# A two-layer diffusion backbone on one core: folded hi and lo operand in the last feed-forward block, interleaved merge units, bias rows read from PSUM

## Chip, cores, metric

One NeuronCore of a Trainium2 chip runs the whole program in one launch. The metric is the device time of the execution in microseconds (us), as the median of several runs. Engines: TensorE (PE; its weight loads are PEld), VectorE (DVE), ScalarE (ACT), GpSimd (POOL), SyncE (SP, which issues the weight loads from HBM).

## What is computed

Two layers act on 256 latent tokens and 256 context tokens of width 1024. Each layer is a half-step SwiGLU feed-forward, a token mixer with three branches that are merged by sigmoid gates and projected by `w_o`, and a second half-step SwiGLU feed-forward, each behind an RMS norm with a modulation (shift, scale and gate columns computed from the conditioning vector). In the second layer the mixer's output and the second feed-forward are needed for the latent tokens only.

```python
def swiglu(u, w_in, w_out):
    a, g = jnp.split(u @ w_in, 2, axis=-1)
    return (jax.nn.silu(g) * a) @ w_out
...
    for l in range(DEPTH):
        x = x + 0.5 * mx[2] * swiglu(modulate(rms_norm(x, norm_ffn1[l]), mx[0], mx[1]), ffn1_w_in[l], ffn1_w_out[l])
        yx, yh = token_mixer(ux, uh, w_in[l], ...)
        x = x + mx[5] * yx
        x = x + 0.5 * mx[8] * swiglu(modulate(rms_norm(x, norm_ffn2[l]), mx[6], mx[7]), ffn2_w_in[l], ffn2_w_out[l])
    return rms_norm(x, final_norm)
```

All inputs are float32. The feed-forward width is 2816, 22 chunks of 128.

## The kernel before

**Data.** Activations lie transposed: `x[128, 8, 512]` has 8 chunks of 128 channels, with the latent tokens in columns 0 to 255 and the context tokens behind. Every operand of a projection is held as a rounded part and a remainder, `u_hi` and `u_lo` (`h_hi`/`h_lo` for the hidden activations, `mg_hi`/`mg_lo` for the merged branches), all fp32r. A product is three matmuls into one PSUM bank (`three_of`, L1285 to L1288): `w_hi` x hi, `w_hi` x lo, `w_lo` x hi. Layer 1's mixer output and second feed-forward run on 256 columns, everything ahead of them on 512.

**Weights.** A unit is a block of up to 8 slices of 128 x 128 (8 in an input unit, 6 and 5 in the two units of an output chunk). Four ring slots hold units. For each, SP loads `w_raw` once POOL is done with the slot (`load`, L395), ACT rounds it to `w_hi` once PE has used the slot (`hi`, L521), POOL subtracts (`lo`, L489) in two instructions, after each of which PE may start on that part, and PE multiplies (`products`). The order is written out by hand on each engine: `Phase` only numbers the units, and ACT's roundings stand between its other work at fixed places.

**Feed-forward** (`ffn` on each engine). Two halves of 11 hidden chunks. A step computes the up and the gate unit of a hidden chunk in banks 2b and 2b + 1; ACT's `silu` (L624) takes the gate, DVE's `hidden` (L996) multiplies, casts to `h_hi` and subtracts to `h_lo`. On ACT the two roundings for the next step stand ahead of the Silu of a step. Then 8 output chunks, each of two units in bank 4 or 5; DVE's `update` (L978) adds the bank, scaled by the gate column, to `x`. In the second half ACT squares the updated chunk (`square_at`, L539) and DVE adds the square; for the very last norm DVE also scales the chunk (L1059). In that half the roundings for the output chunk after next stand behind the square.

**Norm and first products.** Ahead of a block's first two units the squares must be summed. PE starts them early on `x` scaled by `colA` (`first_scaled`, `first_split`), works out the mean square after slice 1 and spreads the reciprocal root after slice 4 (`pair`, `mean_square`, `spread`), and DVE and ACT then make the true `u_hi` and `u_lo` chunk by chunk (`norm`), which step 1 uses slice by slice.

**Merge** (`wo` in each engine's block). The gate loop ends with DVE's `mg_hi` and `mg_lo` of the last chunk (L1241, L1243). PE then runs 8 units one after the other, in banks 2 and 3 in turn; only unit 0 waits for the merged slices one by one. DVE makes the columns of the next norm and then updates, adds squares and splits for each chunk; ACT rounds two units ahead, squares and scales.

**Start.** PE transposes the bias rows into bank 6, DVE copies them to `vec` in SBUF, and `columns_norm` (L868) adds them to the modulation columns (L876, L877) and applies the norm's gain (L878), for the first norm in two calls of four chunks.

## Time and profile before

| | us |
|---|---|
| median of 3 runs | 2023.06 |
| lowest and highest run | 2020.56, 2025.05 |
| the profiled execution's own time | 2022.01 |
| its span, first to last instruction | 2020.2 |
| PE busy, share of the span | 1962.2, 97% |
| POOL, DVE, ACT busy | 1006.0, 773.1, 655.2 |

The span is what the trace's clock covers, from 0 to 2020.2 us; the time of the execution has 1.8 us around it. Shown durations of matmuls overlap, as they are pipelined, so the distance of two starts is what one costs. In a row of the timeline the bracket at the end gives the idle time of that engine before the row and what ended it.

### The profile page before, as it was taken

Reading aid. Unit: us, or ns where it says so; the run is one execution under the profiler, and the core shown is the slowest. Engines: PE = TensorE matmul, PEld = TensorE weight load, DVE = VectorE, ACT = ScalarE, POOL = GpSimd, SP = SyncE. Lnnn points to the kernel's source line nnn. Section 1 sums busy time; section 2 is a strip of 40 time slices with the busy share of each in tenths; the row PEclk is TensorE's granted clock in tenths of the full one; section 3 lists DMA queues with packets and bytes.
Section 4 is the critical chain, followed back from the end, with each engine's and each line's share of the span. In section 5 each row is a group of like instructions: output and inputs, shape, how many; then the busy total and the mean of one; then the engine's idle time right before and its main releaser. Section 6 shows DMA issues by size and latency. Waiting matters only on the chain.

```text
span 2020.2 us, 29286 instructions
## 1 busy us (share of the span) xinstructions
PE 1962.2 (97%) x10550; PEld 1609.4 (80%) x10550; DVE 773.1 (38%) x1278; ACT 655.2 (32%) x1031; POOL 1006.0 (50%) x835
## 2 busy tenths in 40 slices
PE   6999999999999999999999999999999899999998
PEld 4777777787667888877877887788778677998998
DVE  4322122357762224623122353221233875564214
ACT  3211211243452223412211243222123444444433
POOL 2444444343213544545544445454445433988997
PEclk9999999999999999999999999999999999999999
DMA  9555655343112333553354236434523422655664
GB/s 338 171 179 181 195 189 181 122 113 108 43 43 64 102 94 94 172 183 114 117 165 129 72 112 224 159 96 142 179 67 105 142 75 58 183 166 158 184 181 131
DMA packets 413575, 279.25 MB, mean 138 GB/s; under 512 B 25346, under 2 KB 398588, under 8 KB 406060
## 3 DMA queue, kind: packets, MB, share of 16 engines
q1 hardware_dynamic: 401868, 206.79, 34.6%
q10 hardware_dynamic: 11520, 71.05, 9.6%
q8 instruction: 62, 1.02, 0.2%
q14 instruction: 29, 0.24, 0.0%
q0 software_dynamic: 96, 0.16, 0.0%
HBM read 276.92 MB, written 1.05 MB: 138 GB/s over the span
## 4 chain that ended last, share of the span: by engine, by line
PE 84%; POOL 5%; issue 5%; DVE 4%; DMA 1%; ACT 1%; SPq 0%; POOLq 0%; DVEq 0%; ACTq 0%
PE bank L1286 26%; PE bank L1287 26%; PE bank L1288 25%; POOL w_lo L494 5%; PE bank L1395 3%; DVE u_lo L943 1%; PE bank L1653 1%; PE bank L1635 1%; PE bank L1588 1%; DMA w_raw<-in_ffn_w_in 1%; DVE tmp L930 1%; DVE rstd L1112 1%; PE bank L1535 1%; DVE qk L1103 0%; SPq L403 0%
## 5 line engine op out<-in xcount | busy, mean ns | idle before, releaser
L494 POOL TENSOR_TENSOR w_lo<-w_raw,w_hi 128x512 fp32r<-128x512 f32 (+2 forms) x824 | 1003.4, 1247 | 1003.0 <-ACT w_hi L526 1002.2
L1286 PE MATMUL bank<-u_hi,w_hi 128*128 128x512 f32 (+2 forms) x2008 | 723.2, 360 | 16.6 <-DVE u_lo L943 12.4
L1287 PE MATMUL bank<-u_lo,w_hi 128*128 128x512 f32 (+2 forms) x2008 | 713.7, 355 | 0.0
L1288 PE MATMUL bank<-u_hi,w_lo 128*128 128x512 f32 (+2 forms) x2008 | 712.9, 355 | 0.0
L1286 PEld LDWEIGHTS bank<-u_hi,w_hi 128*128 128x128 f32 x2008 | 380.6, 190 | 97.1 <-DVE hf L999 21.0
L526 ACT ACTIVATE w_hi<-w_raw 128x1024 fp32r<-128x1024 f32 (+2 forms) x412 | 385.3, 968 | 178.1 <-PE bank L1288 164.3
L1288 PEld LDWEIGHTS bank<-u_hi,w_lo 128*128 128x128 f32 x2008 | 380.5, 189 | 53.9
L1287 PEld LDWEIGHTS bank<-u_lo,w_hi 128*128 128x128 f32 x2008 | 380.9, 190 | 52.3 <-issue 0.8
L999 DVE TENSOR_TENSOR hf<-bank,sg 128x512 f32<-128x512 f32 (+1 forms) x85 | 53.2, 625 | 613.5 <-ACT sg L628 613.5
L1286 PE MATMUL bank<-h_hi,w_hi 128*128 128x512 f32 (+1 forms) x704 | 256.0, 364 | 0.0
L1287 PE MATMUL bank<-h_lo,w_hi 128*128 128x512 f32 (+1 forms) x704 | 255.4, 363 | 0.0
L1288 PE MATMUL bank<-h_hi,w_lo 128*128 128x512 f32 (+1 forms) x704 | 255.2, 363 | 0.0
L628 ACT ACTIVATE sg<-bank 128x512 f32<-128x512 f32 (+1 forms) x85 | 46.3, 544 | 638.3 <-PE bank L1288 638.3
L983 DVE SCALAR_TENSOR_TENSOR x<-bank,colG,x 128x256 f32<-128x256 f32 (+1 forms) x136 | 60.6, 480 | 276.3 <-PE bank L1288 275.7
L1286 PEld LDWEIGHTS bank<-h_hi,w_hi 128*128 128x128 f32 x704 | 132.9, 189 | 25.6 <-DVE x L983 5.0
L1288 PEld LDWEIGHTS bank<-h_hi,w_lo 128*128 128x128 f32 x704 | 132.9, 189 | 20.7
L1287 PEld LDWEIGHTS bank<-h_lo,w_hi 128*128 128x128 f32 x704 | 132.9, 189 | 20.4
L1007 DVE TENSOR_TENSOR h_lo<-hf,h_hi 128x512 fp32r<-128x512 f32 (+2 forms) x88 | 125.5, 1426 | 4.6
L541 ACT ACTIVATE sq<-x 128x512 f32<-128x512 f32 (+3 forms) x48 | 26.9, 560 | 179.4 <-DVE x L983 179.3
L1233 DVE TENSOR_TENSOR tmp<-bank,sig 128x512 f32<-128x512 f32 (+1 forms) x42 | 20.8, 551 | 161.5 <-PE bank L1288 161.5
L814 ACT ACTIVATE sig<-bank 128x512 f32<-128x512 f32 (+1 forms) x42 | 20.6, 491 | 160.0 <-PE bank L1288 160.0
L1395 PE MATMUL bank<-mod_w,sil 128*32 128x512 f32 x512 | 61.6, 598 | 0.0
(170 smaller groups left out, 1523.7 us busy)
## 6 DMA issues: line engine op xcount, KB each, us to landing
w_raw<-in_ffn_w_in SPq DMA_DIRECT2D x176, 512.0 KB, 3.8
mod_w<-in_mod_w ACTq DMA_DIRECT2D x56, 1024.0 KB, 6.9
w_raw<-in_w_in SPq DMA_DIRECT2D x68, 512.0 KB, 3.7
w_raw<-in_ffn_w_out SPq DMA_DIRECT2D x64, 384.0 KB, 3.4
w_raw<-in_ffn_w_out SPq DMA_DIRECT2D x64, 320.0 KB, 3.3
mod_first<-in_mod_w SPq DMA_DIRECT2D x4, 2048.0 KB, 14.3
mod_w<-in_mod_w ACTq DMA_DIRECT2D x16, 512.0 KB, 5.5
w_raw<-in_w_o SPq DMA_DIRECT2D x16, 512.0 KB, 4.2
```

What stands on the lines that cost most here:

```text
L494: pool.tensor_tensor(w_lo[:, slot, k0:k1, :], w_raw[:, slot, k0:k1, :], w_hi[:, slot, k0:k1, :].bitcast(F32), ALU.subtract).then_inc(S("w_ ...
L526: act.activation(w_hi[:, slot, 0:n, :], w_raw[:, slot, 0:n, :], ACT.Copy).then_inc(S("w_hi_ready"), 1)
L541: act.activation(sq[:, par, 0:n], x[:, bass.ds(m, 1), 0:n].rearrange("p a n -> p (a n)"), ACT.Square).then_inc(S("sq_ready"), 1)
L628: act.activation(sg[:, b, 0:n], bank[:, 2 * b + 1, 0:n], ACT.Silu).then_inc(S("silu_ready"), 1)
L983: last = dve.scalar_tensor_tensor(out=xs, in0=bank[:, b, cols], scalar=colG[:, k, v, bass.ds(m, 1)], in1=xs, op0=ALU.mult, op1=ALU.add)
L999: dve.tensor_tensor(hf[:, b, 0:n], bank[:, 2 * b, 0:n], sg[:, b, 0:n], ALU.mult).then_inc(S("h_prod"), 1)
L1007: dve.tensor_tensor(h_lo[:, bass.ds(s, 1), 0:n].rearrange("p a n -> p (a n)"), hf[:, b, 0:n], hs.bitcast(F32), ALU.subtract).then_inc(S("h ...
L1233: last = dve.tensor_tensor(tmp[:, j, 0:n], bank[:, 3 + j, 0:n], gates, ALU.mult)
L1286: pe.matmul(dst, w_hi[:, slot, kk, :], hi_, start=start, stop=False)
L1287: pe.matmul(dst, w_hi[:, slot, kk, :], lo_, start=False, stop=False)
L1288: return pe.matmul(dst, w_lo[:, slot, kk, :], hi_, start=False, stop=stop)
L1395: last = pe.matmul(bank[32 * q:32 * q + 32, 6, :].rearrange("p (a i) -> p a i", i=32), sil[:, 2 * b + par, :], w[:, q], start=b == 0 and p ...
```

## The change

- **Last feed-forward block** (layer 1, second feed-forward, 256 columns). The remainder is stored in the unused columns 256 to 511 of the rounded part's tile (`lo_half`). `w_hi` then multiplies both in one matmul of 512 columns, and `w_lo` the rounded part in one of 256, into the first half of the same bank (`folded`). The halves of the bank are added by DVE: with two reductions a step in the hidden steps (`add_halves`, to banks 6 and 7), which the Silu and the multiplication wait for; by two updates of `x` one after the other in the output chunks (`update_halves`). Not folded are the first step, the last step of each half and the last output chunk.
- **Merge, both layers.** Units 0 and 1 run interleaved, slice by slice, in banks 2 and 6; units 2 to 7 follow in turn, each waiting for the update of the chunk two before it. ACT rounds three units ahead, across the border to the feed-forward's first three units; the norm there rounds one unit fewer.
- **First norm.** The bias rows are transposed into bank 4, and `columns_norm(0)` reads them there instead of from `vec`.

```diff
@@ -270,6 +270,10 @@
+    def wo_bank(m):
+        return 6 if m == 1 else 2 + m % 2
     def first_sig(j, n):
@@ -284,6 +288,8 @@
     bank = ctx.enter_context(nc.psum_tensor("bank", [P, 8, 512], F32))
+    vec_bank = bank[:, 4, 0:DEPTH * V_ROWS].rearrange("p (l r) -> p l r", l=DEPTH)
@@ -376,6 +382,26 @@
         return tuple(a[:, :, cols] for a in first_x(k))
+    def folded_step(l, f, s):
+        return norm_tokens(norm_of(l, f)) == SEQ and not (isinstance(s, int) and s == FH - 1)
+    def folded_unit(l, f, half, i, c):
+        return norm_tokens(norm_of(l, f)) == SEQ and not (half == 1 and isinstance(i, int) and i == DC // 2 - 1 and c == 1)
+    def lo_half(n, hi_, lo_):
+        return hi_[:, :, SEQ:TOK] if n == SEQ else lo_[:, :, 0:n]
+    def u_lo_of(k):
+        return lo_half(norm_tokens(k), u_hi, u_lo)
+    def sums_of(at, b):
+        return bank[:, at, SEQ * b:SEQ * b + SEQ]
@@ -561,7 +587,7 @@
                 root_of(k)
-                for q in (2, 3):
+                for q in (3,) if k % 3 == 2 else (2, 3):
                     hi(ph, q % ph.nu, q // ph.nu)
@@ -622,10 +648,14 @@
                 def silu(s, c, i=0):
-                    act.wait_ge(S("w_used"), finished(phases[l, f, "in", half], 1, c, i, 2))
+                    if folded_step(l, f, s):
+                        act.wait_ge(S("gate_added"), half * (FH - 1) + s)
+                    else:
+                        act.wait_ge(S("w_used"), finished(phases[l, f, "in", half], 1, c, i, 2))
                     b = (s0 + c) % 2
                     wait(act, S("h_prod"), s0 + s - 1)
-                    act.activation(sg[:, b, 0:n], bank[:, 2 * b + 1, 0:n], ACT.Silu).then_inc(S("silu_ready"), 1)
+                    gate = sums_of(6, b) if folded_step(l, f, s) else bank[:, 2 * b + 1, 0:n]
+                    act.activation(sg[:, b, 0:n], gate, ACT.Silu).then_inc(S("silu_ready"), 1)
@@ -836,11 +866,12 @@
             k = norm_of(l, 2)
+            nph = phases[following(key)]
+            ahead = [(ph, q) for q in range(2, DC)] + [(nph, q) for q in range(3)]
+            hi(ph, 0, 1)
             for m in range(DC):
-                if m + 2 < DC:
-                    hi(ph, m % 2, (m + 2) // 2)
-                elif m + 2 == DC:
-                    first_hi(following(key))
+                p_, q = ahead[m + 1]
+                hi(p_, q % 2, q // 2)
                 square_at(out_step(l, 0) + m, DC * (k - 1) + m, m % 2, m, norm_tokens(k))
@@ -872,9 +903,10 @@
             both = lambda cols: cols.unsqueeze(1).to_broadcast([P, 2, d1 - d0])
-            gain = vec[:, l, V_N1 + DC * w + d0:V_N1 + DC * w + d1]
-            dve.tensor_tensor(colB[:, k, :, d0:d1], modcol[:, l, :, b0:b1], both(vec[:, l, b0:b1]), ALU.add)
-            link(dve.tensor_tensor(colA[:, k, :, d0:d1], modcol[:, l, :, a0:a1], both(vec[:, l, a0:a1]), ALU.add))
+            rows = vec if k else vec_bank
+            gain = rows[:, l, V_N1 + DC * w + d0:V_N1 + DC * w + d1]
+            dve.tensor_tensor(colB[:, k, :, d0:d1], modcol[:, l, :, b0:b1], both(rows[:, l, b0:b1]), ALU.add)
+            link(dve.tensor_tensor(colA[:, k, :, d0:d1], modcol[:, l, :, a0:a1], both(rows[:, l, a0:a1]), ALU.add))
             link(dve.scalar_tensor_tensor(out=colA[:, k, :, d0:d1], in0=colA[:, k, :, d0:d1], scalar=1.0, in1=both(gain),
@@ -940,7 +972,7 @@
                     cols = slice(SEQ * v, SEQ * v + SEQ)
-                    last = dve.scalar_tensor_tensor(out=u_lo[:, d, cols], in0=tmp[:, d % 3, cols], scalar=colB[:, k, v, d:d + 1],
+                    last = dve.scalar_tensor_tensor(out=u_lo_of(k)[:, d, cols], in0=tmp[:, d % 3, cols], scalar=colB[:, k, v, d:d + 1],
                                                     in1=u_hi[:, d, cols].bitcast(F32), op0=ALU.add, op1=ALU.subtract)
@@ -974,6 +1006,20 @@
+        def add_halves(at, sums):
+            return dve.tensor_reduce(sums, bank[:, at, :].rearrange("p (h n) -> p n h", h=2), AX_X, ALU.add)
+        def update_halves(done, b, m, k, count):
+            dve.wait_ge(S("w_used"), done)
+            xs = x[:, bass.ds(m, 1), 0:SEQ].rearrange("p a n -> p (a n)")
+            for h, added in ((0, "x_half_done"), (1, "x_done")):
+                if h:
+                    dve.wait_ge(S("x_half_done"), count)
+                dve.scalar_tensor_tensor(out=xs, in0=bank[:, b, SEQ * h:SEQ * h + SEQ], scalar=colG[:, k, 0, bass.ds(m, 1)],
+                                         in1=xs, op0=ALU.mult, op1=ALU.add).then_inc(S(added), 1)
         def update(done, b, m, k, n):
@@ -992,11 +1038,17 @@
-                def hidden(s, c):
+                def hidden(s, c, i=0):
                     b = (s0 + c) % 2
+                    if folded_step(l, f, s):
+                        dve.wait_ge(S("w_used"), finished(phases[l, f, "in", half], 1, c, i, 2))
+                        add_halves(2 * b + 1, sums_of(6, b)).then_inc(S("gate_added"), 1)
+                        add_halves(2 * b, sums_of(7, b)).then_inc(S("up_added"), 1)
+                        dve.wait_ge(S("up_added"), half * (FH - 1) + s)
+                    up = sums_of(7, b) if folded_step(l, f, s) else bank[:, 2 * b, 0:n]
                     dve.wait_ge(S("silu_ready"), s0 + s + 1)
-                    dve.tensor_tensor(hf[:, b, 0:n], bank[:, 2 * b, 0:n], sg[:, b, 0:n], ALU.mult).then_inc(S("h_prod"), 1)
+                    dve.tensor_tensor(hf[:, b, 0:n], up, sg[:, b, 0:n], ALU.mult).then_inc(S("h_prod"), 1)
                     split_hidden(s, b)
@@ -1004,7 +1056,7 @@
                     dve.wait_ge(S("h_hi_done"), s0 + s + 1)
-                    dve.tensor_tensor(h_lo[:, bass.ds(s, 1), 0:n].rearrange("p a n -> p (a n)"), hf[:, b, 0:n],
+                    dve.tensor_tensor(lo_half(n, h_hi, h_lo)[:, bass.ds(s, 1)].rearrange("p a n -> p (a n)"), hf[:, b, 0:n],
                                       hs.bitcast(F32), ALU.subtract).then_inc(S("h_ready"), 1)
@@ -1030,8 +1082,8 @@
                     else:
-                        hidden(0 + i * 2, 0)
-                    hidden(1 + i * 2, 1)
+                        hidden(0 + i * 2, 0, i)
+                    hidden(1 + i * 2, 1, i)
                     wide_extract(mods, i)
@@ -1048,7 +1100,11 @@
                     for c in range(2):
-                        update(finished(phases[l, f, "out", half], 1, c, i, 2), 4 + c, c + i * 2, k, n)
+                        done = finished(phases[l, f, "out", half], 1, c, i, 2)
+                        if folded_unit(l, f, half, i, c):
+                            update_halves(done, 4 + c, c + i * 2, k, half * DC + c + 1 + i * 2)
+                        else:
+                            update(done, 4 + c, c + i * 2, k, n)
                         if half == 1:
@@ -1067,7 +1123,7 @@
         dve.wait_ge(S("vec_t"), 1)
-        dve.tensor_copy(vec[:], bank[:, 6, 0:DEPTH * V_ROWS].rearrange("p (l r) -> p l r", l=DEPTH)).then_inc(S("vec_ready"), 1)
+        dve.tensor_copy(vec[:], vec_bank).then_inc(S("vec_ready"), 1)
         dve.wait_ge(S("vec_ready"), 1)
@@ -1249,7 +1305,7 @@
             for m in range(DC):
-                update(finished(phases[l, "wo"], m % 2, m // 2), 2 + m % 2, m, k, late_tokens(l))
+                update(finished(phases[l, "wo"], m % 2, m // 2), wo_bank(m), m, k, late_tokens(l))
                 add_squares(DC * k + m, m % 2, norm_tokens(k + 1))
@@ -1267,7 +1323,7 @@
     def _(pe):
-        def products(ph, j, c, i, per, dst, hi_, lo_, k0, n, start, stop, k_wait=None):
+        def products(ph, j, c, i, per, dst, hi_, lo_, k0, n, start, stop, k_wait=None, both_in=None):
@@ -1276,7 +1332,11 @@
                     k_wait(k0 + kk)
-                last = three(dst, slot, kk, hi_, lo_, k0 + kk, n, start and kk == 0, stop and kk == nk - 1)
+                ends = start and kk == 0, stop and kk == nk - 1
+                if both_in is None:
+                    last = three(dst, slot, kk, hi_, lo_, k0 + kk, n, *ends)
+                else:
+                    last = folded(both_in, slot, kk, hi_[:, k0 + kk], *ends)
             last.then_inc(S("w_used"), 1)
@@ -1286,6 +1346,13 @@
             return pe.matmul(dst, w_lo[:, slot, kk, :], hi_, start=False, stop=stop)
+        def folded(at, slot, kk, both, start, stop):
+            if start:
+                pe.matmul(bank[:, at, :], w_hi[:, slot, kk, :], both, start=True, stop=False)
+            last = pe.matmul(bank[:, at, 0:SEQ], w_lo[:, slot, kk, :], both[:, 0:SEQ], start=False, stop=False)
+            return last if start else pe.matmul(bank[:, at, :], w_hi[:, slot, kk, :], both, start=False, stop=stop)
@@ -1309,7 +1376,9 @@
                     ends = kk == 0, kk == DC - 1
-                    if not early:
+                    if not early and norm_tokens(k) == SEQ:
+                        last = folded(d, s, kk, u_hi[:, kk], *ends)
+                    elif not early:
                         last = three(bank[:, d, 0:nn], s, kk, u_hi, u_lo, kk, nn, *ends)
@@ -1423,7 +1492,8 @@
                     for j in range(2):
-                        products(ph, j, c, i, 2, bank[:, 2 * b + j, 0:n], u_hi, u_lo, 0, n, True, True)
+                        products(ph, j, c, i, 2, bank[:, 2 * b + j, 0:n], u_hi, lo_half(n, u_hi, u_lo), 0, n, True, True,
+                                 both_in=2 * b + j if folded_step(l, f, s) else None)
@@ -1448,8 +1518,9 @@
                                     pe.wait_ge(S("h_ready"), s0 + kc + 1)
-                            products(ph, j, c, i, 2, bank[:, 4 + c, 0:n], h_hi, h_lo, j * FFN_OUT[0], n, j == 0, j == 1,
-                                     hidden_wait if c == 0 else None)
+                            products(ph, j, c, i, 2, bank[:, 4 + c, 0:n], h_hi, lo_half(n, h_hi, h_lo), j * FFN_OUT[0], n,
+                                     j == 0, j == 1, hidden_wait if c == 0 else None,
+                                     4 + c if folded_unit(l, f, half, i, c) else None)
                         if c == 0 and mods and i in mods:
@@ -1459,7 +1530,7 @@
         for l in range(DEPTH):
-            last = pe.transpose(bank[:, 6, V_ROWS * l:V_ROWS * (l + 1)], vec_rows[:, l, :], ident[0:V_ROWS, 0:V_ROWS])
+            last = pe.transpose(bank[:, 4, V_ROWS * l:V_ROWS * (l + 1)], vec_rows[:, l, :], ident[0:V_ROWS, 0:V_ROWS])
         last.then_inc(S("vec_t"), 1)
@@ -1704,18 +1775,19 @@
-            def body(i):
-                for c in range(2):
-                    for j in range(2):
-                        if c == 0 and j == 1:
-                            pe.wait_ge(S("prod_done"), MG0 + DC)
-                        pe.wait_ge(S("x_done"), m0 - 1 + 2 * c + j + i * 4)
-
-                        def merged(kc):
-                            if c == 0 and j == 0:
-                                pe.wait_ge(S("mg_ready"), MG0 + kc + 1)
-                        products(ph, j, c, i, 2, bank[:, 2 + j, 0:n], mg_hi, mg_lo, 0, n, True, True, merged)
-            turns(pe, 2, body)
+            slots, goals = zip(*(ph.at(j, 0)[:2] for j in range(2)))
+            pe.wait_ge(S("x_done"), m0)
+            for kk in range(DC):
+                if kk in (0, LO_SPLIT):
+                    pe.wait_ge(S("w_lo_ready"), goals[1] * 2 + (2 if kk else 1))
+                pe.wait_ge(S("mg_ready"), MG0 + kk + 1)
+                for j in range(2):
+                    last = three(bank[:, wo_bank(j), 0:n], slots[j], kk, mg_hi, mg_lo, kk, n, kk == 0, kk == DC - 1)
+                    if kk == DC - 1:
+                        last.then_inc(S("w_used"), 1)
+            for m in range(2, DC):
+                pe.wait_ge(S("x_done"), m0 + m - 1)
+                products(ph, m % 2, m // 2, 0, 2, bank[:, wo_bank(m), 0:n], mg_hi, mg_lo, 0, n, True, True)
             ffn(l, 2)
```

## Rows read from the trace of the kernel before

**Rows 1.** The page, busy time of each engine.
```profile
PE 1962.2 (97%) x10550; PEld 1609.4 (80%) x10550; DVE 773.1 (38%) x1278; ACT 655.2 (32%) x1031; POOL 1006.0 (50%) x835
```
**Rows 2.** Busy time by stretch; columns after the length: engines, granted clock, DMA share, GB/s.
```profile
1787.20:1833.20 46.00, 37.40 (x297) 35.87 (x295) 37.64 (x62) 26.10 (x43) 34.48 (x26) 1.00 0.50 147
1833.20:1885.10 51.90, 51.90 (x432) 51.90 (x433) 15.28 (x29) 18.55 (x25) 45.84 (x36) 1.00 0.56 164
```
**Rows 3.** Timeline of PE: last matmuls of merge units 1 and 2, layer 0.
```profile
781.11 0.39 PE L1288 MATMUL bank<-mg_hi,w_lo 128*128 128x512 f32 x1
...
786.55 0.39 PE L1288 MATMUL bank<-mg_hi,w_lo 128*128 128x512 f32 x1
```
**Rows 4.** Timeline at the start, POOL, DVE and PE.
```profile
24.77 4.95 POOL L494 TENSOR_TENSOR w_lo<-w_raw,w_hi 128x512 fp32r<-128x512 f32 x4 [21.09 <-ACT w_hi L526]
...
26.14 1.14 DVE L876 TENSOR_TENSOR colB<-modcol,vec 128x8 f32<-128x8 f32 x1
...
27.39 1.12 DVE L878 SCALAR_TENSOR_TENSOR colA<-colA,vec 128x8 f32<-128x8 f32 x1
...
31.41 0.77 PE L1286 MATMUL bank<-u_hi,w_hi 128*128 128x512 f32 x1 [5.54 <-DVE u_lo L943]
...
44.65 0.17 DVE L876 TENSOR_TENSOR colB<-modcol,vec 128x8 f32<-128x8 f32 x1
```
**Rows 5.** Timeline at the merge of layer 1, PE, DVE, ACT, POOL.
```profile
1792.13 0.39 PE L1286 MATMUL bank<-mg_hi,w_hi 128*128 128x256 f32 x1 [2.22 <-DVE mg_lo L1243]
...
1815.00 0.36 PE L1286 MATMUL bank<-u_hi,w_hi 128*128 128x258 f32 x1 [2.09 <-POOL w_lo L494]
...
1793.86 0.48 DVE L983 SCALAR_TENSOR_TENSOR x<-bank,colG,x 128x256 f32<-128x256 f32 x1
...
1804.92 0.47 DVE L983 SCALAR_TENSOR_TENSOR x<-bank,colG,x 128x256 f32<-128x256 f32 x1
...
1795.10 1.04 ACT L526 ACTIVATE w_hi<-w_raw 128x1024 fp32r<-128x1024 f32 x1
...
1796.22 19.94 POOL L494 TENSOR_TENSOR w_lo<-w_raw,w_hi 128x512 fp32r<-128x512 f32 x14 [5.42 <-ACT w_hi L526]
```
**Rows 6.** Timeline at the norm behind the merge, DVE and POOL.
```profile
1814.50 0.53 DVE L898 TENSOR_TENSOR ssq<-ssq,sq 128x256 f32<-128x256 f32 x1 [0.48 <-ACT sq L541]
...
1819.77 0.87 DVE L930 SCALAR_TENSOR_TENSOR tmp<-x,colA,bank 128x256 f32<-128x256 f32 x2 [1.78 <-PE bank L1373]
1820.83 1.59 DVE L943 SCALAR_TENSOR_TENSOR u_lo<-tmp,colB,u_hi 128x256 fp32r<-128x256 f32 x1 [0.19 <-ACT u_hi L581]
...
1822.74 1.11 DVE L943 SCALAR_TENSOR_TENSOR u_lo<-tmp,colB,u_hi 128x256 fp32r<-128x256 f32 x1
...
1818.35 5.21 POOL L494 TENSOR_TENSOR w_lo<-w_raw,w_hi 128x512 fp32r<-128x512 f32 x4 [2.18 <-ACT w_hi L526]
```
**Rows 7.** Timeline of DVE: update behind merge unit 1, layer 0.
```profile
781.54 0.88 DVE L983 SCALAR_TENSOR_TENSOR x<-bank,colG,x 128x256 f32<-128x256 f32 x2 [1.47 <-PE bank L1288]
```
**Rows 8.** Groups by line and shape, DVE: reductions that read PSUM.
```profile
L1156 DVE TENSOR_REDUCE smax<-bank 128x2 f32<-128x1024 f32 x24 | 29.3, 1221 | 7.4 <-PE bank L1588 7.1
...
L1156 DVE TENSOR_REDUCE smax<-bank 128x2 f32<-128x512 f32 x12 | 8.2, 685 | 0.9 <-PE bank L1588 0.7
```
**Rows 9.** Timeline of one hidden step, PE, ACT and POOL.
```profile
1856.20 0.28 PE L1288 MATMUL bank<-u_hi,w_lo 128*128 128x256 f32 x1
...
1856.60 0.38 ACT L628 ACTIVATE sg<-bank 128x256 f32<-128x256 f32 x1 [3.48 <-PE bank L1288]
...
1858.15 5.21 POOL L494 TENSOR_TENSOR w_lo<-w_raw,w_hi 128x512 fp32r<-128x512 f32 x4 [0.57 <-ACT w_hi L526]
```
**Rows 10.** Timeline of an output chunk of half 1, PE, ACT and POOL.
```profile
1991.92 0.28 PE L1288 MATMUL bank<-h_hi,w_lo 128*128 128x256 f32 x1
...
1993.14 0.42 ACT L541 ACTIVATE sq<-x 128x256 f32 x1 [2.12 <-DVE x L983]
...
1994.38 1.30 POOL L494 TENSOR_TENSOR w_lo<-w_raw,w_hi 128x512 fp32r<-128x512 f32 x1 [0.22 <-ACT w_hi L526]
```

## The prediction, made before the change was measured

> **What bounds the kernel now.** I read the busy table first: TensorE is busy 97% of the span [rows 1]. So only stretches in which it stops, or runs matmuls that cost more than their columns, can be won. The busy time by stretch comes next [rows 2]: in layer 1, between the last gate unit and the second step of the last feed-forward block (1787.2 to 1833.2), PE works 37.4 of 46.0 us; from there on it never stops (51.90 of 51.90 us). There the only gain is in the cost of a matmul. Third comes the timeline around each stop.
>
> A matmul of 256 columns starts 51.90 / 432 = 0.120 us after the one before [rows 2]; one of 512 columns takes (786.55 - 781.11) / 24 = 0.2267 us [rows 3]. Twice the columns cost 1.89 times as much: each matmul carries some 13 ns that don't depend on its columns.
>
> **Part 1, the bias rows from PSUM.** Before the first real matmul (31.41 [rows 4]) DVE works out the columns of the first norm. Its first addition and its last step take 1.14 and 1.12 us; the same additions cost 0.17 us at 44.65, when POOL is idle [rows 4]. At 26.14 POOL is inside a run of four subtractions (24.77 for 4.95 us), and both operations end with one of them. They read two SBUF operands. DVE operations with one PSUM operand don't stretch while POOL runs: the update in the merge loop takes 0.47 to 0.48 us beside a POOL that doesn't pause [rows 5]. The change makes one operand PSUM, so I take 0.17 for both: 0.97 + 0.95 = 1.9 us less, on the path (columns, scaling, `u_hi`, `u_lo`, PE). Bounds: 0 if the wait comes with the instruction and not with the operand, or if a weight load is late for a PE that arrives earlier; up to 2.6 if PE, which starts there at 1.2 GHz (0.77 us for its first matmul [rows 4], 0.39 for a like one later [rows 3]), has less of its work behind it at that clock when it gets 2.4 GHz back. Moving the transposes to bank 4 costs nothing: that bank is next written hundreds of matmuls later.
>
> **Part 2, the merge units, layer 1.** PE stops 2.22 us at 1792.13 for the last `mg_lo` [rows 5]. With units 0 and 1 interleaved it has 14 triples, 14 x 0.36 = 5.04 us from 1787.2, to do before it needs that slice, so it arrives at 1792.27 and the stop is gone. But both units now end together, and unit 2 writes unit 0's bank: it waits for the update of chunk 0, which DVE, behind its column work, starts at 1793.86 and ends at 1794.34. PE goes on at about 1794.5, where it now does at 1792.13 + 0.36 + 2.88 = 1795.4: 0.9 us won of 2.2. Six more units bring it to 1811.8.
>
> Then the next stop, 2.09 us at 1815.00, for `w_lo` [rows 5]. POOL idled 5.42 us before 1796.22, because the rounding at 1795.10 stood behind ACT's wait for the first chunk. It then makes 14 subtractions in 19.94 us, 1.42 each. Rounding three ahead puts unit 3 in that idle time, so all later ones come two subtractions earlier: the first half of FFN unit 1 is done after 11, at 1796.22 + 11 x 1.42 = 1811.9, and the pair starts some 3 us earlier. Most is lost at once: the mean square after two slices needs the squares of all eight chunks, and DVE's addition of the last (1814.50 + 0.53 [rows 6]) doesn't move, since DVE's loop of update, square, addition and split, about 2.87 us a chunk, is full. PE waits from 1813.4 to 1815.1; three slices later, at 1817.8, it spreads the reciprocal; scaling starts at 1818.4, against 1819.77: 1.35 us. In the norm, u_lo takes 1.59 and 1.11 us instead of some 0.47, the price of such an operation that meets nothing [rows 5], as POOL runs four subtractions (1818.35 for 5.21 us) [rows 6]. One unit of these two is now done earlier, POOL ends near 1820.1, and only the first u_lo waits, some 0.65 us: 1822.74 + 1.11 = 1823.85 becomes 1821.2. From there to the restart at 1833.2 [rows 2] DVE's chain is the limit, and I take **2.65 us** for all of part 2 in layer 1. Bounds: 1.0 (only the first stop's share) and 4.3 (both stops' whole time). SP and POOL issue what they did, in the same order.
>
> **Layer 0 pays.** With 512 tokens no stop existed at the merge, but unit 2 now waits for chunk 0 as well. DVE starts an update 0.43 us after a unit's last matmul and takes 0.88 [rows 3, 7], so 1.31, plus some 0.1 to restart; PE has four matmuls, 0.91 us, in hand. **+0.55 us** (0.3 to 1.2).
>
> **Part 3, the fold.** A slice costs 0.2267 + 0.120 = 0.347 instead of 0.360 us: the columns are the same, one matmul's 13 ns are gone. Step 1 of half 0 lies in the DVE-bound norm. The other 8 + 10 folded steps have 16 slices each: 18 x 16 x 0.0133 = **3.8 us**. The output units of half 0 have 11 slices: 8 x 11 x 0.0133 = **1.2 us**. Bounds: 0 (the weight load behind a short matmul delays the long one) to 6.2 (all 469 folded slices).
> The Trainium skill ("TensorE: Matmul & The Clock Gate", Back-to-back issue gap) gives a matmul at full clock N / 2.4 + 2.5 ns; 376 matmuls fewer would by that be worth 0.9 us, not 5.0. The trace has 120 ns where that rule gives 109, so it speaks against the rule here.
>
> What is added is on DVE and ACT. DVE adds the halves of two banks. The nearest row, a reduction over 512 columns of PSUM, takes 0.69 us [rows 8]; the Silu waits for the first, and the roundings of the step after next wait behind the Silu. Now: last matmul of a step 1856.20, Silu 1856.60, POOL 1858.15, its first subtraction about 1.3 later [rows 9], 3.3 us in all. With 0.69 + 0.1 it is 4.1, and PE needs it after 5.55: hidden. POOL's four subtractions take 5.21 of 5.55 us, a narrow cover; the idle 0.57 before them shrinks to some 0.35.
>
> In the output units of half 1 it isn't hidden: there the roundings stand behind the square of a chunk. From the last matmul of a unit (1991.92) over the update, the square (1993.14) and rounding to POOL's first half, 1994.38 + 1.30, it is 3.76 us [rows 10], and the unit after next starts 3.96 + 0.12 after that matmul: 0.3 us to spare. Updating in two halves adds 0.48 [rows 5] and some 0.04 between them. So a unit starts 3.69 + 4.28 + 0.1 = 8.1 us after the second-last one, against 7.92 now and 7.63 if PE were free. Over units 2 to 7 that is **+0.4 us** against before, where the fold by itself would give -1.1.
>
> **Sum:** -1.9 + 0.55 - 2.65 - 3.8 - 1.2 + 0.4 = -8.6 us against the profiled execution's 2022.0, so 2013.4. The median of the runs (2023.06) lies 1.05 higher, and as medians are compared I forecast **2014.4**.
>
> **Rivals.**
> - *The fold gives nothing* (a 512-column matmul between short ones costs the 13 ns again). For: no row shows that mix. Against: 512 and 256 each keep their distance in a row of matmuls with a weight load each. Then half 1's output units come every 8.24 / 2 us, 1.0 us worse than now, and the sum is -1.9 + 0.55 - 2.65 + 1.0 = -3.0: 2020.1. Chance 0.10. The skill's 2.5 ns rule lands near it, at 2019.
> - *POOL becomes the bound of the folded steps.* DVE's casts now fall inside POOL's run, and each that collides costs POOL up to 0.3 us (four subtractions take 5.21 us in a step [rows 9], 4.95 with nothing beside them but two tiny operations [rows 4]). At 5.65 a step the 3.8 shrink to 2.0: 2016.2. Chance 0.15.
> - *The first norm wins nothing* (PSUM operand waits too): 2016.3. Chance 0.10.
> - *Slower: the gate's reduction starves PE.* If the strided read with PSUM on both sides took several times 0.69, roundings would come late in all 18 steps. A step then lasts half of 5.4 plus the chain; it decides from a chain of 5.7 (a reduction of 2.2 us), and with 3.7 us for a reduction a step is 6.3, 0.75 over the 5.55 of the forecast, eighteen times: 2027.9. Against: the reduction over twice the columns takes 1.22 [rows 8], so the cost follows the columns. Chance 0.04.
>
> **Chances.** The forecast has 0.58; 0.03 is left for cases of the same sign that I don't see. Some 0.2% (4 us) is what a measurement of this kernel can tell from no change, so "faster" is below 2019.0: faster 0.86, same 0.10 (the first rival), slower 0.04. The range takes in the second and third rival, the extra clock gain, and medians that scatter by one or two us: 2010.5 to 2018.8.
>
> **What would show it.** Right: the first real matmul near 29.5 and both column steps near 0.17 us; no stop at the last `mg_lo` but one of about 1.5 us before merge unit 2, and about 0.5 in layer 0; POOL without the 5.4 us gap; folded slices 0.347 us apart; small stops for `w_lo` in the last output units. Wrong: stops for `w_lo` in the folded steps, column steps still above 1 us, or slices at 0.36.

## The result, and the profile after

The changed kernel takes 2019.2 us (median of 17 runs, 2016.8 to 2024.5), the kernel before, timed beside it, 2022.6 (17 runs). The ratio is 0.9983, 95% interval 0.9977 to 0.9989: 3.4 us faster. The forecast was 8.6 us faster, 2014.4, with a range up to 2018.8, and the result lies just above it. The sign was right and the size was not: less than half of the forecast gain came. By the mark that the prediction set itself, 2019.0 for "faster", the median falls just on the side of its "same", which had a chance of 0.10; the interval still tells the 3.4 us from nothing.

I lay both traces side by side at the starts of the same matmuls. The profiled execution after has a span of 2016.2 us, 4.0 below before. The numbers are distances in us between two such starts; the last column has the forecast's terms.

| stretch | before | after | difference | forecast |
|---|---|---|---|---|
| start of the program to the merge of layer 0 | 770.11 | 769.44 | -0.67 | -1.9 |
| merge of layer 0 | 43.64 | 43.95 | +0.31 | +0.55 |
| from there to the merge of layer 1 | 973.48 | 972.19 | -1.29 | 0 |
| start of the merge of layer 1 to the restart behind the norm | 45.96 | 44.90 | -1.06 | -2.65 |
| hidden steps of half 0, from the restart | 51.93 | 51.86 | -0.07 | -1.7 |
| output units of half 0 | 31.68 | 31.46 | -0.22 | -1.2 |
| hidden steps of half 1 | 63.36 | 61.67 | -1.69 | -2.1 |
| output units of half 1 | 31.56 | 32.25 | +0.69 | +0.4 |
| the end | 8.47 | 8.45 | 0.0 | 0 |

The third line isn't the change: its 1.29 us are what a fall of the clock costs in other stretches too. In the execution before, TensorE fell to 1.2 GHz at 1695 in the attention of layer 1, and the one after kept 2.4 GHz there. The row is of before; in this view the columns are the length, busy time (and instructions) of PE, PEld, DVE, ACT and POOL, the granted clock, the DMA share and GB/s.

```profile
1695.00:1698.40 3.40, 3.29 (x16) 3.32 (x17) 0.69 (x1) 0.60 (x1) 1.24 (x2) 0.50 0.16 45
```

The same view of the changed kernel, for the five stretches from the start of the merge to the last output unit (it answers to [rows 2]), and under it the page's busy table (to [rows 1]):

```profile
1785.58:1830.48 44.90, 37.47 (x281) 34.63 (x279) 37.91 (x62) 24.45 (x40) 34.13 (x25) 0.99 0.52 151
1830.48:1882.34 51.86, 51.86 (x305) 45.93 (x305) 30.39 (x47) 20.33 (x27) 45.41 (x36) 0.97 0.55 160
1882.34:1913.80 31.46, 31.00 (x179) 26.85 (x178) 12.52 (x21) 14.21 (x18) 29.57 (x33) 1.00 0.70 204
1913.80:1975.47 61.67, 61.67 (x369) 54.51 (x368) 35.25 (x52) 24.02 (x32) 57.02 (x45) 1.00 0.60 177
1975.47:2007.72 32.25, 31.79 (x189) 27.29 (x187) 15.42 (x32) 13.08 (x22) 27.07 (x30) 1.00 0.46 135
```
```profile
PE 1958.6 (97%) x10081; PEld 1584.2 (79%) x10081; DVE 816.2 (40%) x1331; ACT 655.5 (33%) x1031; POOL 1004.9 (50%) x835
```

TensorE issues 469 matmuls fewer, which is the number of folded slices. The steps behind the restart are where the fold should show best, and they gained nothing: their granted clock is 0.97. Stretch by stretch:

**The start.** Timeline of DVE, PE and the chain of waits, changed kernel, against [rows 4]:

```profile
26.27 0.16 DVE L908 TENSOR_TENSOR colB<-modcol,bank 128x8 f32<-128x8 f32 x1
...
26.54 0.16 DVE L910 SCALAR_TENSOR_TENSOR colA<-colA,bank 128x8 f32<-128x8 f32 x1
...
28.58 1.92 DVE L975 SCALAR_TENSOR_TENSOR u_lo<-tmp,colB,u_hi 128x256 fp32r<-128x256 f32 x2 [0.19 <-ACT u_hi L607]
...
30.65 0.76 PE L1346 MATMUL bank<-u_hi,w_hi 128*128 128x512 f32 x1 [4.65 <-DVE u_lo L975]
...
39.74 0.64 PE L1451 MATMUL bank<-mod_first,sil 128*32 128x512 f32 x4 [0.43 <-DMA mod_first<-in_mod_w]
```
```profile
25.21 14.40 DMA mod_first<-in_mod_w
```

Both column steps take 0.16 us, as forecast. But the remainder of the first chunk now begins at 28.58, just as POOL's fourth subtraction does, and reads two SBUF operands itself: two halves in 1.92 us where they took 0.88 before. The first real matmul comes 0.76 us earlier and not 1.9. And at 39.74 TensorE waits for the last modulation load, issued at 25.21 and landed at 39.60. In the first trace of before this load landed at 39.21, 1.2 us ahead of its use at 40.41, so no more than 1.2 of the 1.9 us could arrive. How late it lands differs from execution to execution: in the second trace of before (e16) it landed at 41.65 and TensorE waited 1.36 us for it.

**The merge of layer 1**, DVE, POOL and PE, against [rows 5]; first the cast and the subtraction of the last slice in the kernel before:

```profile
1791.24 0.29 DVE L1241 CAST mg_hi<-tmp 128x256 f32 x1
1791.65 0.42 DVE L1243 TENSOR_TENSOR mg_lo<-tmp,mg_hi 128x256 f32 x1
```

The changed kernel:

```profile
1789.59 1.16 DVE L1297 CAST mg_hi<-tmp 128x256 f32 x1
1790.87 1.28 DVE L1299 TENSOR_TENSOR mg_lo<-tmp,mg_hi 128x256 f32 x1
...
1785.19 6.68 POOL L520 TENSOR_TENSOR w_lo<-w_raw,w_hi 128x512 fp32r<-128x512 f32 x5
1796.30 1.30 POOL L520 TENSOR_TENSOR w_lo<-w_raw,w_hi 128x512 fp32r<-128x512 f32 x1 [4.43 <-ACT w_hi L552]
...
1792.20 0.38 PE L1346 MATMUL bank<-mg_hi,w_hi 128*128 128x256 f32 x1 [1.43 <-DVE mg_lo L1299]
1794.47 0.38 PE L1346 MATMUL bank<-mg_hi,w_hi 128*128 128x256 f32 x1 [1.29 <-DVE x L1029]
...
1815.18 0.61 PE L1435 MATMUL bank<-ones_mean,ssq 128*128 128x1 f32 x4 [1.26 <-DVE ssq L930]
```

The stop at the last merged slice is still there, 1.6 us in starts. The merge began 1.65 us earlier than before (1785.58), but the last `mg_lo` ends at 1792.15 instead of 1792.08: its cast and subtraction take 1.16 and 1.28 us instead of 0.29 and 0.42, since POOL now subtracts unit 3 beside them until 1791.87. POOL's idle time, which I wanted to fill, only moved: it still waits for ACT's rounding behind the first chunk.

**The restart behind the norm, and a folded slice:**

```profile
1830.48 0.79 PE L1353 MATMUL bank<-u_hi,w_hi 128*128 128x512 f32 x1 [1.77 <-DVE hf L1075]
...
1831.49 0.63 PE L1355 MATMUL bank<-u_hi,w_hi 128*128 128x512 f32 x1
1831.92 0.41 PE L1354 MATMUL bank<-u_hi,w_lo 128*128 128x256 f32 x1
...
1836.87 0.39 PE L1355 MATMUL bank<-u_hi,w_hi 128*128 128x512 f32 x1
1837.10 0.27 PE L1354 MATMUL bank<-u_hi,w_lo 128*128 128x256 f32 x1
1837.21 0.40 PE L1355 MATMUL bank<-u_hi,w_hi 128*128 128x512 f32 x1
```

At the restart a 512-column matmul holds TensorE for 0.43 us: 1.2 GHz. Later it is 0.234 us in the mean, with 0.116 for the 256-column one between two of them: 0.350 a slice, where 0.2267 + 0.120 = 0.347 was forecast.

**Output chunk 2 of half 0**, DVE and PE, first the update of chunk 0 and the start of chunk 2 in the kernel before:

```profile
1892.12 0.48 DVE L983 SCALAR_TENSOR_TENSOR x<-bank,colG,x 128x256 f32 x1 [0.46 <-DVE colG L893]
...
1893.04 0.28 PE L1286 MATMUL bank<-h_hi,w_hi 128*128 128x256 f32 x1
```

The changed kernel:

```profile
1885.23 0.70 DVE L923 TENSOR_TENSOR colG<-modcol,vec 128x8 f32<-128x8 f32 x1
1885.97 1.23 DVE L925 TENSOR_SCALAR colG<-colG 128x8 f32<-128x8 f32 x1
1887.23 0.38 DVE L923 TENSOR_TENSOR colG<-modcol,vec 128x8 f32<-128x8 f32 x1
1887.64 1.23 DVE L925 TENSOR_SCALAR colG<-colG 128x8 f32<-128x8 f32 x1
1889.32 2.06 DVE L1020 SCALAR_TENSOR_TENSOR x<-bank,colG,x 128x256 f32 x4 [0.45 <-DVE colG L925]
...
1890.64 0.47 PE L1353 MATMUL bank<-h_hi,w_hi 128*128 128x512 f32 x1 [0.46 <-DVE x L1020]
```

Four operations on 8 columns take 3.5 us beside POOL, so the update of chunk 0 starts 3 us after its last matmul. Before, that left 0.43 us in hand (update until 1892.60, chunk 2 from 1893.04). Two updates instead of one, and a faster TensorE, turn it into a stop, 0.70 us with the slow first matmul.

### The profile page after: what moved, and what is told of

It reads as the page before. It is cut to its first block, busy times and chain, and to the rows that moved or that the text cites. A ratio compares the mean times of both kernels' runs of the same rounds, so it can differ in the third digit from the quotient of the medians.

```text
span 2016.2 us, 28399 instructions
## 1 busy us (share of the span) xinstructions
PE 1958.6 (97%) x10081; PEld 1584.2 (79%) x10081; DVE 816.2 (40%) x1331; ACT 655.5 (33%) x1031; POOL 1004.9 (50%) x835
## 4 chain that ended last, share of the span: by engine, by line
PE 89%; DVE 5%; issue 2%; SPq 1%; ACT 1%; POOL 1%; DMA 1%; DVEq 0%; POOLq 0%; ACTq 0%
PE bank L1346 25%; PE bank L1347 25%; PE bank L1348 25%; PE bank L1355 4%; PE bank L1464 3%; PE bank L1354 2%; PE bank L1706 1%; PE bank L1659 1%; PE bank L1724 1%; POOL w_lo L520 1%; SPq L425 1%; DMA mod_first<-in_mod_w 1%; DVE tmp L962 1%; DVE u_lo L975 1%; PE bank L1353 1%
## 5 line engine op out<-in xcount | busy, mean ns | idle before, releaser
L1346 PE MATMUL bank<-u_hi,w_hi 128*128 128x512 f32 (+1 forms) x1704 | 636.2, 373 | 9.6 <-DVE u_lo L975 9.0
L1348 PE MATMUL bank<-u_hi,w_lo 128*128 128x512 f32 (+1 forms) x1704 | 627.2, 368 | 0.0
L1347 PE MATMUL bank<-u_lo,w_hi 128*128 128x512 f32 (+1 forms) x1672 | 618.9, 370 | 0.0
L1346 PEld LDWEIGHTS bank<-u_hi,w_hi 128*128 128x128 f32 x1704 | 322.4, 189 | 88.7 <-DVE hf L1051 21.0
L1348 PEld LDWEIGHTS bank<-u_hi,w_lo 128*128 128x128 f32 x1704 | 322.2, 189 | 53.8
L1347 PEld LDWEIGHTS bank<-u_lo,w_hi 128*128 128x128 f32 x1672 | 316.4, 189 | 51.8 <-issue 0.5
L1347 PE MATMUL bank<-h_lo,w_hi 128*128 128x512 f32 x528 | 205.7, 390 | 0.0
L1059 DVE TENSOR_TENSOR h_lo<-hf,h_hi 128x512 fp32r<-128x512 f32 x66 | 110.1, 1668 | 2.3
L1355 PE MATMUL bank<-u_hi,w_hi 128*128 128x512 f32 x266 | 95.8, 399 | 0.0
L1354 PE MATMUL bank<-u_hi,w_lo 128*128 128x256 f32 x304 | 79.9, 283 | 1.4 <-DVE u_hi L975 1.4
```

Of the source, the lines that this page charges most:

```text
L1059: dve.tensor_tensor(lo_half(n, h_hi, h_lo)[:, bass.ds(s, 1)].rearrange("p a n -> p (a n)"), hf[:, b, 0:n], hs.bitcast(F32), ALU.subtract). ...
L1346: pe.matmul(dst, w_hi[:, slot, kk, :], hi_, start=start, stop=False)
L1347: pe.matmul(dst, w_hi[:, slot, kk, :], lo_, start=False, stop=False)
L1348: return pe.matmul(dst, w_lo[:, slot, kk, :], hi_, start=False, stop=stop)
L1354: last = pe.matmul(bank[:, at, 0:SEQ], w_lo[:, slot, kk, :], both[:, 0:SEQ], start=False, stop=False)
L1355: return last if start else pe.matmul(bank[:, at, :], w_hi[:, slot, kk, :], both, start=False, stop=stop)
```

## The experiments

Sixteen runs, unless said otherwise edits of the changed kernel. Ratios are to the kernel before, timed on the same chip. One interval is some 0.001 or 2 us wide to each side, so single mends of 0.3 to 1.5 us can't be told apart by it; for them I read the stretches of the trace, which repeat within some 0.1 us where code and clock are the same (the kernel before profiled once more, e16, within 0.03: 45.94, 51.94, 31.68, 63.36 and 31.56 us). The start alone scatters by more.

| run | ratio (95%) | merge 1 to restart | to out 0 | out 0 | in 1 | out 1 |
|---|---|---|---|---|---|---|
| e1 rows from SBUF | 0.9980 (0.9971, 0.9989) | 44.85 | 51.94 | 31.39 | 61.69 | 32.34 |
| e2 late rounding | 0.9981 (0.9972, 0.9990) | 44.26 | 52.15 | 31.50 | 61.69 | 32.36 |
| e3 outputs unfolded | 0.9975 (0.9966, 0.9984) | 46.13 | 50.64 | 31.68 | 61.70 | 31.55 |
| e4 fold alone | 0.9984 (0.9975, 0.9993) | 45.90 | 50.58 | 31.47 | 61.70 | 32.28 |
| e5 POOL held | 0.9984 (0.9975, 0.9994) | 44.90 | 52.13 | 31.42 | 61.69 | 32.30 |
| e6 and loads swapped | 0.9988 (0.9979, 0.9997) | 44.87 | 52.15 | 31.41 | 61.68 | 32.29 |
| e7 merge as before | 0.9986 (0.9977, 0.9995) | 47.27 | 50.64 | 30.79 | 61.67 | 32.42 |
| e8 filled | 0.9982 (0.9973, 0.9991) | 44.90 | 50.64 | 31.45 | 61.69 | 32.28 |
| e9 three banks | 0.9978 (0.9969, 0.9987) | 44.88 | 52.14 | 31.42 | 61.67 | 32.28 |
| e10 split from PSUM | 0.9984 (0.9975, 0.9994) | 43.89 | 52.14 | 31.39 | 61.68 | 32.26 |
| e11 mends | 0.9977 (0.9967, 0.9988) | 44.26 | 52.17 | 30.91 | 61.69 | 31.56 |
| e12 mends and split | 0.9960 (0.9946, 0.9973) | 42.73 | 52.03 | 30.88 | 61.68 | 31.56 |
| e13 restart filled | 0.9979 (0.9969, 0.9989) | 44.92 | 50.56 | 31.41 | 61.67 | 32.27 |
| e14 merge alone | 0.9997 (0.9988, 1.0006) | 46.25 | 53.18 | 31.68 | 63.36 | 31.55 |
| e15 best of all | 0.9943 (0.9929, 0.9956) | 40.64 | 50.64 | 30.88 | 61.67 | 31.56 |

**e1, the first norm undone.**

```diff
-            rows = vec if k else vec_bank
+            rows = vec
```

> The changed kernel, with the bias rows of the first norm read from SBUF again. Theory A: the PSUM operand does shorten both column operations of DVE (1.14 and 1.12 us to 0.16 each), but the remainder of the first chunk then meets POOL's fourth subtraction (1.53 us for it) and the third modulation round waits for its load, so that only 0.7 us reach the work behind it. Undone, the first real matmul comes 0.8 us later (31.4 instead of 30.65), the stretch behind the rounds 0.7 us later, and from the merge of layer 1 on all of it that the 1.2 GHz stretches of the two executions don't cover: +0.7 us against the changed kernel. Rival B (the forecast's size): the first norm won 1.9 us, and undoing it costs 1.9 us. Rival C: DVE's chain at the merge swallows whatever came earlier, and the end doesn't move at all.

```profile
26.02 1.13 DVE L908 TENSOR_TENSOR colB<-modcol,vec 128x8 f32<-128x8 f32 x1
...
27.27 1.11 DVE L910 SCALAR_TENSOR_TENSOR colA<-colA,vec 128x8 f32<-128x8 f32 x1
...
31.29 0.77 PE L1346 MATMUL bank<-u_hi,w_hi 128*128 128x512 f32 x1 [5.53 <-DVE u_lo L975]
```

The operand is the cause: back in SBUF, both steps take 1.1 us again. The first real matmul comes at 31.29 and the matmuls behind the third round 0.85 us later than in the changed kernel. Theory A; the forecast's 1.9 is out. C is out too by the stretches, as the merge of layer 1 keeps its own length (44.85 us) whatever comes earlier; the ratios can't tell A from C.

**e2, unit 3 rounded behind the columns.**

```diff
                 p_, q = ahead[m + 1]
+                if m == 0:
+                    act.wait_ge(S("shift_ready"), k)
                 hi(p_, q % 2, q // 2)
```

> The changed kernel, with ACT's rounding of merge unit 3 held until DVE has finished the columns of the next norm. Theory A: the rounding three ahead lets POOL run beside DVE's last cast and subtraction of the gate chain; those take 1.16 and 1.28 us instead of 0.29 and 0.43, 1.7 us in all, which ate what the interleaving won at the last slice. Held back, cast and subtraction take 0.3 and 0.43, the stop at the last merged slice (1.6 us) goes to about 0, merge unit 2 starts near 1792.7 instead of 1794.5 and the second step restarts 1.5 to 1.8 us earlier (near 1828.9): -1.7 us against the changed kernel. Rival B: the loop of the merge is limited by POOL's subtractions, which now start 3 us later; then the pair behind the merge starts no earlier than in the changed kernel and nothing is won (0 to +1 us).

```profile
1792.51 0.29 DVE L1299 CAST mg_hi<-tmp 128x256 f32 x1
1792.93 0.43 DVE L1301 TENSOR_TENSOR mg_lo<-tmp,mg_hi 128x256 f32 x1
```

Cast and subtraction are back at 0.29 and 0.43, the stop at the last slice is gone, and unit 2 starts 7.18 us after the merge's start instead of 8.89: 1.71 earlier, as A had it. But at the restart only 0.64 us of it is left (44.26). The pair behind the merge waits 0.85 us for POOL, and the mean square comes 28.95 us after the merge's start instead of 29.60. So A's mechanism holds and its size doesn't: 1.1 us go in DVE's loop of update, square, addition and split. Groups by line, the eight splits of the changed kernel and of this run (count, then busy time and mean ns):

```profile
L938 DVE SCALAR_TENSOR_TENSOR u_lo<-x,colA,u_hi 128x256 fp32r<-128x256 f32 x8 | 11.1, 1386 | 0.0
...
L940 DVE SCALAR_TENSOR_TENSOR u_lo<-x,colA,u_hi 128x256 fp32r<-128x256 f32 x8 | 12.1, 1513 | 0.0
```

In the changed kernel POOL still idles at the first split, which takes 0.48 us (1795.30); here POOL already runs and all eight wait, which is 1.0 us more.

**e3, output units not folded.** `folded_unit` returns False.

> The changed kernel, with all output units back at three matmuls of 256 columns and one update; the hidden steps stay folded. Theory A: the fold in the output units costs as much as it wins: in half 0 it saved 0.9 us of matmuls and lost 0.70 at chunk 2, which waits for the late update; in half 1 it lengthens the loop through update, square, rounding and subtraction. Unfolded, output half 0 takes 31.7 instead of 31.5 us, output half 1 33.6 instead of 34.3: -0.5 us against the changed kernel. Rival B: the stops come from the earlier arrival of PE behind the folded hidden steps, not from the output units' own form; then they stay, the matmuls cost 1.8 us more, and the kernel is 1 to 2 us slower.

Output half 0 takes 31.68 instead of 31.46 us and half 1 31.55 instead of 32.25: 0.48 us won. Theory A. In this execution the fall to 1.2 GHz came inside the merge (46.13) and not at the restart.

**e4, the fold alone** (on the kernel before).

> The kernel before with the fold of the last feed-forward block alone: merge, rounding order and first norm as before. Theory A: a folded slice takes 0.350 us (0.234 + 0.116) and not 0.347, so 18 hidden steps of 16 slices win 18 x 16 x 0.010 = 2.9 us; output half 0 wins 0.2, output half 1 loses 0.7: -2.4 us against the kernel before, with the steps from the restart behind the norm on 0.16 us shorter each. Rival B (the forecast's sizes): 3.8 + 1.2 - 0.4 = -4.6 us. Rival C: the stretch at 1.2 GHz at the restart (1.4 us, seen in the changed kernel alone) belongs to the fold: then it is seen here too and about 1.0 us is left.

```profile
1833.42:1884.00 50.58, 50.58 (x304) 44.83 (x305) 30.43 (x47) 20.36 (x27) 45.45 (x36) 1.00 0.57 164
...
1915.47:1977.17 61.70, 61.70 (x370) 54.50 (x369) 35.30 (x52) 24.45 (x32) 56.78 (x45) 1.00 0.61 178
```

1.35 + 0.21 + 1.66 - 0.72 = 2.5 us won, and the granted clock at the restart is 1.00. Theory A: the hidden steps win 3.0 us and not 3.8, and the output units lose half a microsecond between them. The ratio, 0.9984, can't be told from the changed kernel's 0.9983: the fold alone gives what the whole change gives, as far as the timing can tell.

**e5 and e6, the start.** e5 holds POOL's fourth subtraction, e6 swaps the loads as well.

```diff
+                if ph.g0 == 0 and isinstance(i, int) and i == 0 and c == 0 and j == 1 and k0:
+                    pool.wait_ge(S("u_ready"), 1)
```
```diff
         load_early(0)
-        load_early(1)
-        for G in range(2, N_START):
-            load_first(G)
+        load_first(2)
+        load_early(1, (0,))
+        load_first(3)
+        load_early(1, (1,))
```

> The changed kernel, with POOL's fourth subtraction of the start held until the remainder of the first chunk is there. Theory A: the remainder then takes 0.47 us a half instead of 1.53 for the first, and the first real matmul comes at 29.5 to 29.7 instead of 30.65. The third modulation round still waits for its load, which lands near 39.6, so everything behind it comes when it came before: 0 us against the changed kernel (-0.1 to +0.1). Rival B: the load isn't the limit, the rounds follow the matmuls, and the 1.1 us arrive behind them.

> The run before, and the two modulation loads of the start issued ahead of the two weight loads that they stood behind (one each), with ACT's rounding of the last of these units behind the copy of the last round. Theory A: the third modulation round no longer waits for its load (which lands 1.3 to 2.6 us earlier), so the 1.1 us of the held subtraction reach the work behind the rounds: the matmuls behind the third round start near 38.6 instead of 39.7. What is then late next is the last weight unit: landing near 39.6, rounded by 40.8, its first half subtracted at 42.1, needed near 42; -1.1 us, or up to 0.5 less than that. Rival B: all these loads share one rate of bytes, and what one gains another loses: the weight unit is late by as much, 0 us.

```profile
29.09 0.77 PE L1348 MATMUL bank<-u_hi,w_hi 128*128 128x512 f32 x1 [3.61 <-DVE u_lo L977]
...
38.87 1.06 PE L1453 MATMUL bank<-mod_first,sil 128*32 128x512 f32 x8 [1.20 <-DMA mod_first<-in_mod_w]
```
```profile
42.27 0.47 PE L1350 MATMUL bank<-u_hi,w_hi 128*128 128x512 f32 x1 [1.03 <-POOL w_lo L523]
```

The first fence is of e5: without the collision the first real matmul comes at 29.09, and TensorE then waits 1.20 us for the load. The second is of e6: the load is no longer waited for (the round starts at 37.30), but the weight unit that stood ahead of it is late, by 1.03 us. That is nearer to rival B of e6: while these loads run (26 to 36.5 us), the core moves 383 GB/s before, 386 in the changed kernel and 390 here, and what one gains the other mostly loses. From the first transpose to the 131st matmul on `u` it is 63.7 to 65.0 us in five executions without the first part of the change, 62.4 to 63.4 in seven with it (one more, with a further fall of the clock, 66.2), 62.5 in e5 and 62.1 to 63.1 in the four with the loads swapped. So 0.7 to 1.1 us (the profiled pair, and the means of five and seven) is what the loads leave to be won.

**e7, the merge as before**, the other two parts of the change kept.

> The kernel before with the fold and the first norm's change, the merge and the order of the roundings as before. Theory A: the second part of the change is worth nothing or less: between the start of the merge and the restart it wins 1.06 us (44.90 instead of 45.96), in layer 0 it costs 0.3, and in three of the four executions profiled with it TensorE fell to 1.2 GHz at the restart, in the fourth inside the merge (1.4 to 2.6 us), in neither of the two without it. So this kernel is as fast as the changed one or up to 1 us faster: -0.7 - 2.5 = -3.2 us against the kernel before, with no such stretch between the merge and step 4. Rival B: the 1.2 GHz stretches fall by chance in every kernel alike; then this one is 0.8 us slower than the changed one and shows them too in some executions.

Its ratio, 0.9986, can't be told from the changed kernel's 0.9983. There is no fall at the restart, but one in the merge (47.27 instead of 45.96), so the clock part of theory A, as I put it, fell: the old merge can have one too. Output half 0 took 30.79 us here, 0.6 to 0.7 less than in every other run with it folded: POOL's subtractions fell otherwise, the `colG` work was done earlier, and the update of chunk 0 started 5.82 us after the half's first matmul (1894.62 and 1888.80) instead of 6.98, with no stop at chunk 2.

**e8, filled stops.** Ten unused matmuls before merge unit 2, seven meant for the restart.

> The changed kernel, with matmuls whose result nobody reads in two stops of TensorE in layer 1: ten of 256 columns in the 1.45 us before merge unit 2, seven of 512 columns in the 1.94 us before the second step of the last feed-forward block. Theory A: TensorE falls to 1.2 GHz there because it has stopped or run thinly since the merge; with the stops filled it keeps 2.4 GHz, the matmuls behind the restart start 0.116 and 0.234 us apart from the first on, and 1.4 us are won: -1.4 us against the changed kernel. Rival B: the fall comes from the thin stretch of the norm, which isn't filled; then the time stays or is some 0.1 us longer.

No fall at the restart. But the seven weren't issued: the stretch has 290 matmuls against 281, and the stop of 1.95 us is as it was. Their place was in a branch that this layer doesn't take. So the run shows nothing of the filling at the restart, only that the fall can stay away without it; e11 and e12, with the same ten, had the fall.

**e9, three banks.** Banks 2, 6, 3, 2, 6, 3, 2, 3 for the eight merge units, each unit waiting for the update of the chunk that last used its bank.

> The changed kernel, with the merge units over three banks (2, 6, 3, 2, 6, 3, 2, 3), so that unit 2 no longer waits for the update of chunk 0. Theory A: in layer 0 the stop before unit 2 (0.52 us) goes, and of the 0.30 us that the merge there lost 0.3 come back. In layer 1 unit 2 starts 1.45 us earlier, but the mean square waits for DVE's addition of the last squares, whose loop of update, square, addition and split sets its time: the restart keeps its distance from the start of the merge (44.9 us). Against the changed kernel -0.3 us. Rival B: PE's delay is what DVE's loop follows; then layer 1 wins up to 1.4 us too, and the distance falls to 43.5.

Layer 0's merge takes 43.30 us instead of 43.95, less than the 43.64 before the change. In layer 1 it is 44.88 against 44.90: TensorE starts unit 2 earlier and stops later. Theory A.

**e10, the split from PSUM.**

```diff
+                act.activation(scaled_bank(m), x[:, m, 0:SEQ], ACT.Copy, scale=colA[:, k, 0, m:m + 1])
...
+                    last = dve.tensor_tensor(ls, scaled_bank(m), hs.bitcast(F32), ALU.subtract)
```

> The changed kernel, with one operand of DVE's split in the merge of layer 1 taken from PSUM: ACT writes the scaled chunk there as well (one operation of some 0.45 us more per chunk), and DVE subtracts the rounded part from it. Theory A: the split takes 1.39 us in the mean because it reads two SBUF operands while POOL runs, not for its work; with one operand in PSUM it takes 0.42 to 0.48 beside the same POOL, DVE's loop gets shorter than PE's 2.88 us a unit, the 1.42 us that the mean square waits for the squares go, and the restart comes 1.4 us earlier. Rival B: the wait comes with any write to SBUF or with POOL being busy at all; then the split stays above 1 us, and ACT's added operation makes the loop longer (0 to +1 us).

Groups by line in the merge, DVE (count, then busy time and mean ns, then idle time):

```profile
L938 DVE TENSOR_TENSOR ssq<-ssq,sq 128x256 f32<-128x256 f32 x8 | 10.5, 1314 | 3.9 <-ACT sq L571 3.9
...
L947 DVE TENSOR_TENSOR u_lo<-bank,u_hi 128x256 fp32r<-128x256 f32 x8 | 3.3, 412 | 0.4 <-ACT u_hi L582 0.4
```

The split falls from 1386 to 412 ns, so A is right on the operand. But the wait moves to the next operation with two SBUF operands: the addition of the squares goes from 620 to 1314 ns. 1.0 us is won, not 1.4.

**e11 and e12, mends together.** Held and swapped start, late rounding, ten unused matmuls in the merge, chunk 0 of half 0 and all of half 1 unfolded; e12 with the split.

> The changed kernel with the mends of the runs before together: POOL held and loads swapped at the start, the rounding behind the columns, the two stops filled, output chunk 0 of half 0 and all output chunks of half 1 unfolded. Theory A, the sum of what each gave: -0.5 (start) - 0.65 (rounding) - 1.2 (filled) - 0.5 (half 0, the stop at chunk 2 less the lost fold of one chunk) - 0.7 (half 1) = -3.5 us against the changed kernel, from the restart to the last output unit 145.1 instead of 147.2 to 147.5 us. Rival B: the mends overlap (what the rounding wins is spent at the mean square, the restart is at 2.4 GHz only where TensorE stopped as long as before): -2 us.

> The run before with the split from PSUM as well. Theory A: with DVE's loop out of the way, POOL's subtractions are next: they start 3 us later than in the changed kernel but no longer lose time to DVE, 1.27 instead of 1.42 us each; the mean square waits no longer, and the restart comes 0.7 to 1.4 us earlier than in the run before. Rival B: the late rounding and POOL's pace set the pair's start (the pair waited 0.85 us for POOL in the run with the late rounding alone), and the split adds nothing: within 0.3 us of the run before.

e11: output half 0 at 30.91, half 1 at 31.56, 1.2 us together and each as expected; the merge as in e2; the start and the unfilled restart gave nothing. Rival B is nearer. e12: 42.73, 1.5 us less than e11, a little more than theory A of that run had, but not in its way: POOL takes 1.39 us a subtraction and not 1.27, and the mean square still waits 1.06 us (1.23 in e11), as the addition of the squares now takes 1447 ns.

**e13, the restart filled, now truly.**

```diff
+                    if half == 0 and n == SEQ and isinstance(i, int) and i == 0:
+                        for _ in range(7):
+                            pe.matmul(bank[:, 4, :], ones_r[:], u_hi[:, 0, :], start=True, stop=True)
```

> The changed kernel, with seven matmuls of 512 columns whose result nobody reads between the first pair of steps and the second step of the last feed-forward block, so that TensorE is busy for 1.6 of the 1.95 us that it waits there (in the run with two filled stops these seven were not issued, since their place was in a branch that this layer doesn't take). Theory A: TensorE falls to 1.2 GHz at the restart because it ran thinly just before; with that stop filled it keeps 2.4 GHz there, and output half 0 begins 50.6 us after the restart instead of 51.9 to 52.2. Rival B: the stops inside the norm (1.37 and 0.85 us apart from the last) are enough for it; then the fall stays, at the restart or a little before, and nothing is won.

```profile
1831.14:1881.70 50.56, 50.56 (x304) 44.82 (x305) 30.42 (x47) 20.34 (x27) 45.44 (x36) 1.00 0.56 164
```

Clock 1.00, and 1.30 us less than in the changed kernel. One profile; the other with this filling, e15, has 50.64 and 1.00. As the fall can stay away unfilled too (e8), two executions speak for theory A and don't show it. The timed ratio, 0.9979, is on that side but doesn't settle it.

**e14, the merge alone** (on the kernel before).

> The kernel before with the second part of the change alone: merge units 0 and 1 interleaved, roundings three ahead. Theory A: from the start of the merge of layer 1 to the restart 44.9 us instead of 45.96, in layer 0 43.95 instead of 43.65, so -0.75 us, less 1.3 to 1.4 us where the restart falls to 1.2 GHz: no difference from the kernel before that can be measured. If the fall needs the folded matmuls (which are fewer and leave the weight loads less busy), it isn't seen here. Rival B (the forecast): -2.65 + 0.55 = -2.1 us.

```profile
1786.19:1832.44 46.25, 39.67 (x297) 38.38 (x295) 36.88 (x62) 26.18 (x43) 33.16 (x26) 0.92 0.51 147
1832.44:1885.62 53.18, 53.18 (x432) 53.18 (x433) 15.27 (x29) 18.55 (x25) 45.81 (x36) 0.97 0.55 159
```

Ratio 0.9997: the second part of the change is worth nothing that can be measured. The clock fell in the merge and at the restart (0.92 and 0.97), without a folded matmul anywhere. Theory A: the fall doesn't need the fold.

**e15, best of all.** e12 with the squares in PSUM too (bank 5), three banks, the restart filled, and no filling in the merge.

> The changed kernel with all mends: start, rounding behind the columns, split and squares of the merge of layer 1 from PSUM, three banks, output chunks as in the two runs before, the restart filled (the stop before merge unit 2 isn't there any more and isn't filled). Theory A: with the squares in PSUM too, the addition takes 0.43 instead of 1.45 us, so DVE's loop has no operation left that waits for POOL; the mean square waits less than 0.3 us instead of 1.2 to 1.3, and from the start of the merge to the restart it is 41.5 us (42.7 in the run before, 44.9 in the changed kernel). Layer 0's merge 43.3 instead of 43.95. Sum: -1.2 - 0.65 - 1.4 (where the filled restart keeps 2.4 GHz) against the run before, some -6 us against the changed kernel. Rival B: POOL's roundings, late by the held rounding, set the pair's start; then 42.5.

```profile
L954 DVE TENSOR_TENSOR u_lo<-bank,u_hi 128x256 fp32r<-128x256 f32 x8 | 3.4, 425 | 3.3 <-ACT u_hi L585 3.3
L945 DVE TENSOR_TENSOR ssq<-ssq,bank 128x256 f32<-128x256 f32 x8 | 3.4, 421 | 3.6 <-ACT bank L574 3.6
```
```profile
1784.72:1825.36 40.64, 38.40 (x288) 35.79 (x286) 28.09 (x62) 27.38 (x48) 31.61 (x25) 1.00 0.57 167
1825.36:1876.00 50.64, 50.64 (x304) 44.86 (x305) 30.43 (x47) 20.34 (x27) 45.44 (x36) 1.00 0.57 165
```

2011.5 us, 0.9943 (0.9929 to 0.9956): faster than before and than the changed kernel, whose interval begins at 0.9977. DVE's loop has no operation left that waits for POOL, the mean square doesn't wait, and from the merge to the restart it takes 4.3 us less than in the changed kernel, where 3.4 were expected. What is next is POOL: its 16 subtractions run without a pause for 20.11 us, and TensorE waits 0.58 us for them ahead of the pair. So this part of rival B holds, its 42.5 us don't. The ratios are 8 us apart, where theory A had some 6.

**e16, the kernel before once more**, one profile.

> The kernel before once more, for its profile: whether TensorE falls to 1.2 GHz at the restart behind the norm also without the change. Theory A: it can fall there in any of these kernels, and where a thin stretch is caught differs from execution to execution; the one profile of before and two of kernels with the old merge showed none at the restart, one of the latter one in the merge. Rival B: only the new merge brings it. The stages themselves repeat: from the start of the merge to the restart 45.96 us plus what a fall adds, step 2 to output half 0 51.93 us.

No fall between the merge and the output units. With it there are four executions with the old merge, one of which fell (e7, in the merge), and twelve with the new one and the restart unfilled, eleven of which fell: ten at the restart, e14 among them, and e3 in the merge. These counts point to the new merge. The granted clock of whole executions doesn't bear them out: in the mean it is 0.9947 over the eleven timed ones of e14 and 0.9946 over the nineteen of the kernel before beside them, where one more fall in each would lower it by some 0.0008 (an estimate from the row at 1695: half the clock for its 3.4 of 2020 us). With values rounded to 0.001 that is thin too. So whether the new merge brings more falls stays open, and so does what in it would.

## Why the forecast missed

Two of the prediction's other times lie near the result by accident: 2020.1, where the fold gives nothing, and the 2019 of the 2.5 ns rule. The fold gave 2.5 us in all (e4), and the time is late for other reasons.

**The start (forecast -1.9, measured -0.67).** The step that failed is "on the path": I took the two column steps as shortened with nothing in their place. That the PSUM operand takes the wait away was right (0.16 us each against 1.1, e1). But the next operation of the same kind moved into POOL's way (1.53 us for its first half), and behind it the modulation load set the end (e5), with no better order to be had (e6). My bound "0 if a weight load is late" named the kind of limit; I gave it no time, though the landing of the last load could have been read in the trace before (39.21, used from 40.41).

**Layer 0 (+0.55, measured +0.31).** The stop came as forecast: 0.52 us before unit 2, 0.63 with the slow first matmul. The step that failed is "with 512 tokens no stop existed at the merge". The trace before has one at the last merged slice:

```profile
774.64 0.39 PE L1288 MATMUL bank<-mg_hi,w_lo 128*128 128x512 f32 x1
775.09 0.50 PE L1286 MATMUL bank<-mg_hi,w_hi 128*128 128x512 f32 x1
775.42 0.40 PE L1287 MATMUL bank<-mg_lo,w_hi 128*128 128x512 f32 x1
```

The starts are 0.45 and 0.33 us apart instead of 0.2267: 0.33 us, which the interleaving takes away, and 0.63 - 0.33 is the 0.3 measured. With three banks (e9) only the gain is left, 43.30 against 43.64.

**Layer 1's merge and norm (-2.65, measured -1.06, and 1.3 given back at the restart in this execution).** Two steps failed. "With units 0 and 1 interleaved the stop is gone" held DVE's last `mg_lo` where it was. It moved 1.7 us away from the merge's start, by the very rounding that I wanted for POOL's idle time (e2). That is how the restart came where I had forecast it (1830.48, and 1833.19 - 2.65 is 1830.54) while everything ahead of it was 1.65 us earlier: the agreement is an accident. The same holds for the mean square, forecast at 1815.1 and come at 1815.18. Of the 1.6 us missing, e2 gets back 0.64 without that rounding; the other 1.0 is the first chunk's split, which then waits for POOL like the other seven. Two things were right: that DVE's loop sets the mean square (e9, e10 and e15), and the way from there to the restart, 15.4 us forecast and 15.3 measured. The second failed step is one I didn't take: I looked for what TensorE does at 1.2 GHz at the start alone, and not behind the stops of the norm, where it fell in ten of twelve profiles. Its share in the medians stays open (e16).

**The fold in the hidden steps (-3.8, measured -3.0 in e4).** A mis-sized term. The columns cost what they did, but a 512-column matmul between shorter ones takes 0.234 us and not 0.2267, so a dropped matmul is worth 10 ns and not 13. Neither rival on it held: the steps had no stop for `w_lo`, and POOL kept to 5.23 us for its four subtractions, with 0.2 to 0.5 us idle before them.
The Trainium skill ("TensorE: Matmul & The Clock Gate", Back-to-back issue gap) has 2.5 ns for that share of an isolated matmul, and says that in a stream with weight loads these set the distance too. In this stream with a weight load each, 10 ns were measured for a matmul dropped, so the 2.5 ns don't carry over.

**Output half 0 (-1.2, measured -0.22).** The failed step is that nothing was said of DVE there. Its four `colG` operations take 3.5 us beside POOL, in both kernels, and chunk 2 had 0.43 us in hand.

**Output half 1 (+0.4, measured +0.69).** The mechanism was right: the chain over update, square, rounding and POOL, with small stops of up to 0.4 us at the starts of the units.

The measured terms for the change alone are -0.7 + 0.3 - 1.1 + 1.3 - 3.0 - 0.2 + 0.7 = -2.7 us, and the medians give -3.4 with 1.2 to each side. Without the fall at the restart it is -4.0 us, which lies in that interval as well, so the medians don't say how often it comes. The profiled pair shows -4.0, as the kernel before fell to 1.2 GHz once more than the one after in its attention.

The Trainium skill ("GPSIMD Engine Reference", 1. Specifications) says that POOL shares its SBUF interfaces with VectorE, with contention for DVE instructions with two SBUF inputs or in a 2-port mode. The trace agrees on two SBUF inputs: 1.13 against 0.16 us (e1), 1386 against 412 ns (e10). The cast has one SBUF input and waits as well, 1.16 against 0.29 us (e2); that would fit the second case, but no run here shows in which mode it runs.

## What to carry to other kernels

An operation that gets out of another engine's way makes room for the next one to get into it: follow each saved microsecond through the next operations of the same kind until it reaches the end or a load, and only then count it. Where one engine's long run delays another's short operations, take the operands out of the shared place for the whole loop, not for one operation of it; one alone moves the wait (e10), all together won 4.3 us, with three banks and the later rounding (e15). And before filling an idle stretch of one engine, look at what its neighbour does just then.

## What the runs showed of the hardware

- DVE operations with two SBUF operands wait for POOL's current subtraction and then run: 0.15 us of work took 1.1, 0.42 to 0.48 us took up to 1.5. In the merge of the changed kernel each of the fourteen additions and splits that met POOL ends 0.28 us after one of its subtractions does. With one operand in PSUM they take 0.41 to 0.48 beside the same POOL. A cast from SBUF to SBUF waits too (1.16 instead of 0.29 us), and so does a scaling of 8 columns (1.23).
- Matmul distances at 2.4 GHz: 0.120 us for 256 columns among their like and 0.2267 for 512; mixed, 0.116 and 0.234.
- TensorE fell to 1.2 GHz at stretches with stops, at 1.2 to 1.6 us each time, and not in the same places in each execution: near 1695 in one execution of the kernel before and not in the other. With the stop before the restart filled it kept 2.4 GHz there in both executions; of twelve with the new merge and that stop unfilled, ten fell there.
